# Where the query side's modulation is computed: 32 weight blocks moved from GpSimd and ScalarE to VectorE

## What was changed

The 32 blocks are now loaded by GpSimd's queue into two buffers in the place of xT, once xr has been made from it, and a VectorE instruction multiplies and sums each, in groups of 2 to 8 after the units `na_k` and `na_q`. The silu of `c` is kept in the place of the causal mask, so that it lives on; the bias table's subtractions on GpSimd come between the loads. The bias and the second gain follow the last group.

```diff
-        cb = place("cb", G + 16384, [P, 2, D])
+        cb = [place("cb0", 18432 + C_MASK, [P, D]), place("cb1", G + 16384, [P, D])]
-        pw = [place("pw0", G + 27184, [P, D]), place("pw1", G + 11264, [P, D])]
+        own_w = [place(f"own_w{b}", 21912 + D * b, [P, D]) for b in range(2)]
+OWN_STEPS = {("na_k", 0): 4, ("na_k", 1): 4, ("na_k", 2): 4, ("na_q", 0): 2, ("na_k", 3): 4, ("na_q", 1): 2, ("na_q", 2): 4, ("na_q", 3): 8}
+TAB_FROM = 8
 # GpSimd
-            def multiply_own(n):
-                pool.wait_ge(pw_in[n % 2], 16 * (n // 2 + 1))
-                pool.tensor_tensor(pw[n % 2][:, :], pw[n % 2][:, :], cb[:, 0, :], ALU.mult).then_inc(pw_mul, 1)
...
             for i in range(FT):
-                multiply_own(OWN_EARLY + i)
-
                 pool.wait_ge(a_h, i + 1)
...
-            pool.wait_ge(tab_in, 16)
-            for h in range(NA_HEADS):
-
-                pool.tensor_tensor(tab[:, h, :], cst[0:T2, C_WIN:C_WIN + T1], tab[:, h, :], ALU.subtract).then_inc(tab_done, 1)
+            for n in range(OWN_BLOCKS):
+                if n == 0:
+                    pool.wait_ge(xr_done, KT)
+                if n >= 2:
+                    pool.wait_ge(own_done, n - 1)
+                pool.dma_start(own_w[n % 2][:, :], t["w_mod"][2 * KT + n]).then_inc(own_in[n % 2], 16)
+                h = n - TAB_FROM
+                if 0 <= h < NA_HEADS:
+                    if h == 0:
+                        pool.wait_ge(tab_in, 16)
+                    pool.tensor_tensor(tab[:, h, :], cst[0:T2, C_WIN:C_WIN + T1], tab[:, h, :], ALU.subtract).then_inc(tab_done, 1)
 # ScalarE
-            def sum_own(n):
-
-                act.wait_ge(pw_mul, n + 1)
-                b = 2 * KT + n
-                act.activation(pw[n % 2][:, :], pw[n % 2][:, :], ACT.Copy, accum_out=mod_sum[:, b:b + 1]).then_inc(pw_sum, 1)
-                if n + 2 < POOL_BLOCKS:
-                    load_own(n + 2)
...
 # VectorE
-            dve.wait_ge(pw_sum, POOL_BLOCKS)
-            bias_mod(0, MOD_BLOCKS, 0).then_inc(mod_vec, 1)
+            bias_mod(0, 2 * KT, 0).then_inc(mod_vec, 1)
...
+                    dve.wait_ge(own_in[n % 2], 16 * (n // 2 + 1))
+                    b = 2 * KT + n
+                    v_.tensor_tensor_reduce(out=own_junk[:, :], in0=own_w[n % 2][:, :], in1=cb[0][:, :], scale=1.0, scalar=0.0,
+                                            op0=ALU.mult, op1=ALU.add, accum_out=mod_sum[:, b:b + 1]).then_inc(own_done, 1)
+
             for n, (name, i) in enumerate(HEAD_UNITS):
                 na_raw(name, i)
                 if n:
                     na_scale(*HEAD_UNITS[n - 1])
                 split_next(name, i)
+                if n < len(HEAD_UNITS) - 1:
+                    own_steps(OWN_STEPS[name, i])
             na_scale(*HEAD_UNITS[-1])
+            own_steps(OWN_STEPS[HEAD_UNITS[-1]])
+            dve.wait_ge(own_done, OWN_BLOCKS)
+            bias_mod(2 * KT, MOD_BLOCKS, 2 * KT).then_inc(mod_vec, 1)
+            dve.wait_ge(mod_vec, 7)
+            v_.scalar_tensor_tensor(gain2, modv[:, 4 * KT:5 * KT], 1.0, vec[:, V_N2:V_N2 + KT], ALU.add, ALU.mult).then_inc(mod_vec, 1)
```

More of the change, by code:

```diff
@@ L145 @@
 CTX_FROM = 10
-POOL_BLOCKS = MOD_BLOCKS - 2 * KT
-MOD_EARLY, OWN_EARLY = 10, 10
+OWN_BLOCKS = MOD_BLOCKS - 2 * KT
+MOD_EARLY = 10
+OWN_STEPS = {("na_k", 0): 4, ("na_k", 1): 4, ("na_k", 2): 4, ("na_q", 0): 2, ("na_k", 3): 4, ("na_q", 1): 2, ("na_q", 2): 4, ("na_q", 3): 8}
+TAB_FROM = 8
 def program(nc, t, out):
@@ L245, in program @@
         r_q = place("r_q", G + 26144, [P, T1])
-        cb = place("cb", G + 16384, [P, 2, D])
+        cb = [place("cb0", 18432 + C_MASK, [P, D]), place("cb1", G + 16384, [P, D])]
         wm = place("wm", G + 22912, [P, 2, D])
-        pw = [place("pw0", G + 27184, [P, D]), place("pw1", G + 11264, [P, D])]
+        own_w = [place(f"own_w{b}", 21912 + D * b, [P, D]) for b in range(2)]
+        own_junk = place("own_junk", G + 4096, [P, D], BF16)
         mod_junk = place("mod_junk", G + 28464, [P, D], BF16)
@@ L365, in program @@
             "ms_ps", "ms_max", "ms_exp", "ms_rden", "ms_norm", "mp_ps", "mp_sb", "mo_ps", "om_h", "om_l"))
-        pw_in, pw_mul, pw_sum = [sem(f"pw_in{b}") for b in range(2)], sem("pw_mul"), sem("pw_sum")
+        own_in, own_done = [sem(f"own_in{b}") for b in range(2)], sem("own_done")
         silu_c, wm_in, mod_done, mod_vec = sem("silu_c"), [sem(f"wm_in{b}") for b in range(2)], sem("mod_done"), sem("mod_vec")
@@ L477, in _ @@
                     pool.wait_ge(x_new, X_BEFORE["mix"] + 4)
-                    pool.dma_start(cb[:, :, :].rearrange("p k n -> p (k n)"), t["cb"]).then_inc(cb_in, 16)
+                    for b in range(2):
+                        pool.dma_start(cb[b][:, :], t["cb"][:, D * b:D * b + D]).then_inc(cb_in, 16)
                 add_square("q", k, acc_q[:, :], sq_x[:, k % 2, :])
-            def multiply_own(n):
-                pool.wait_ge(pw_in[n % 2], 16 * (n // 2 + 1))
-                pool.tensor_tensor(pw[n % 2][:, :], pw[n % 2][:, :], cb[:, 0, :], ALU.mult).then_inc(pw_mul, 1)
[L485 to L493, removed]
+            for k in range(KT):
                 add_square("f", k, acc_f[:, :], sq_x[:, k % 2, :])
             for i in range(FT):
-                multiply_own(OWN_EARLY + i)
                 pool.wait_ge(a_h, i + 1)
@@ L506, in _ @@
             pool.wait_ge(mod_done, len(MOD_STEPS))
-            pool.wait_ge(pw_sum, POOL_BLOCKS)
             pool.wait_ge(hc_l, KT)
@@ L704, in _ @@
             load_mod(1)
-            load_own(0)
-            load_own(1)
             for i in range(1, 4):
@@ L712, in _ @@
                     rstd("q", r_q[:, :], bank(7, T1), 6)
-                    act.wait_ge(cb_in, 16)
-                    act.activation(cb[:, :, :], cb[:, :, :], ACT.Silu).then_inc(silu_c, 1)
+                    act.wait_ge(cb_in, 32)
+                    act.activation(cb[0][:, :], cb[0][:, :], ACT.Silu)
+                    act.activation(cb[1][:, :], cb[1][:, :], ACT.Silu).then_inc(silu_c, 1)
                     act.preload_act_table_set("natural_log_exp_and_others")
@@ L745, in _ @@
             split_next("mem_q", 0)
-            sum_own(0)
             split_next("mem_q", 1)
@@ L750, in _ @@
             load_mod(3)
-            sum_own(1)
             mem_v(0)
@@ L755, in _ @@
             mem_probs(0)
-            sum_own(2)
             split_next("mem_q", 2)
@@ L763, in _ @@
             load_mod(4)
-            sum_own(3)
             split_next("mem_q", 3)
-            sum_own(4)
             mem_out(1)
@@ L771, in _ @@
             split_next("mem_v", 2)
-            sum_own(5)
             mem_probs(3)
@@ L778, in _ @@
             load_mod(5)
-            sum_own(6)
             for i in range(4):
@@ L789, in _ @@
                 split_next("mem_o", i)
-                if i < 3:
-                    sum_own(OWN_EARLY - 3 + i)
                 if i == 0:
@@ L809, in _ @@
                 act.activation(a_hi[:, i, :], ff[:, i % 2, :], ACT.Copy).then_inc(a_h, 1)
-                sum_own(OWN_EARLY + i)
                 b = 1 + (MOD_EARLY + i + 1) // 2
@@ L1151, in mod_step @@
                         dve.wait_ge(mod_done, j)
-                    v_.tensor_tensor_reduce(out=mod_junk[:, :], in0=wm[:, b % 2, :], in1=cb[:, vector, :], scale=1.0, scalar=0.0,
+                    v_.tensor_tensor_reduce(out=mod_junk[:, :], in0=wm[:, b % 2, :], in1=cb[vector][:, :], scale=1.0, scalar=0.0,
                                             op0=ALU.mult, op1=ALU.add,
@@ L1284, in _ @@
             v_.scalar_tensor_tensor(gain1, modv[:, KT:2 * KT], 1.0, vec[:, V_N1:V_N1 + KT], ALU.add, ALU.mult).then_inc(mod_vec, 1)
-            v_.scalar_tensor_tensor(gain2, modv[:, 4 * KT:5 * KT], 1.0, vec[:, V_N2:V_N2 + KT], ALU.add, ALU.mult).then_inc(mod_vec, 1)
+            dve.wait_ge(mod_vec, 5)
+            v_.tensor_tensor(gain1, gain1, vec[:, V_FIN:V_FIN + KT], ALU.mult).then_inc(mod_vec, 1)
             dve.wait_ge(mod_vec, 6)
-            v_.tensor_tensor(gain1, gain1, vec[:, V_FIN:V_FIN + KT], ALU.mult).then_inc(mod_vec, 1)
-            dve.wait_ge(mod_vec, 7)
             dve.wait_ge(rstd_done, FACTORS["e2"])
@@ L1327, in na_scale, with own_steps @@
                                             ALU.mult, ALU.mult).then_inc(hn_done, 1)
+            own_at = [0]
+            def own_steps(count):
+                for _ in range(count):
+                    n = own_at[0]
+                    own_at[0] += 1
+                    if n == 0:
+                        dve.wait_ge(hq_done, KT)
+                    else:
+                        dve.wait_ge(own_done, n)
+                    dve.wait_ge(own_in[n % 2], 16 * (n // 2 + 1))
+                    b = 2 * KT + n
+                    v_.tensor_tensor_reduce(out=own_junk[:, :], in0=own_w[n % 2][:, :], in1=cb[0][:, :], scale=1.0, scalar=0.0,
+                                            op0=ALU.mult, op1=ALU.add, accum_out=mod_sum[:, b:b + 1]).then_inc(own_done, 1)
```

(5 more changed lines are left out.)

## The program it belongs to

```python
def adaln(cond, w_mod, b_mod):           # w_mod: 1024 x 6144
    return jnp.split(jax.nn.silu(cond) @ w_mod + b_mod, N_MOD, axis=-1)

sh1, sc1, g1, sh2, sc2, g2 = adaln(c[:, None, :], p['w_mod'], p['b_mod'])
csh1, csc1, ... = adaln(c_ctx[None, None, :], p['w_mod'], p['b_mod'])
h  = modulate(rms_norm_2(x, p['norm1']), sh1, sc1)       # before the projections
hc = modulate(rms_norm_2(xc, p['norm1']), csh1, csc1)
q, k, v, kc, vc = ...                                    # projections of h and hc
y = neighbourhood_attention(q, k, v, kc, vc, rpb) @ w_o
x = x + g1 * y                                           # after the attention
x = x + g2 * conv_ffn(modulate(rms_norm_2(x, p['norm2']), sh2, sc2), ...)
```

## Where the time went without the edit

| stretch, us | what runs | PE | DVE | ACT | POOL | DMA share |
|---|---|---|---|---|---|---|
| 280 to 320 | memory attention | 31.70 | 31.85 | 17.55 | 13.20 | 0.70 |
| 320 to 360 | memory attention | 35.71 | 22.91 | 16.89 | 7.34 | 0.42 |
| 400 to 450 | gated units | 46.51 | 50.00 | 28.01 | 44.13 | 0.80 |
| 450 to 500 | gated units | 44.62 | 48.27 | 29.20 | 47.39 | 0.83 |
| 620 to 660 | projections | 40.00 | 11.01 | 14.27 | 8.13 | 0.20 |
| 660 to 700 | projections | 40.00 | 9.86 | 11.14 | 0.00 | 0.22 |

### Profiler output for the unedited kernel

One profiled execution on the slowest core, in us unless ns is written; L12 is line 12 of the kernel. 1 busy time (PEld: TensorE's weight loads), 2 busy tenths in 40 slices (PEclk: granted clock), 3 DMA queues, 4 the chain that ended last, 5 costly groups with the idle time before them and its releaser, 6 DMA issues.

```text
span 891.2 us, 14906 instructions; the slowest of 8 cores (878.0 to 891.2 us)
## 1 busy us (share of the span) xinstructions
PE 831.4 (93%) x6242; PEld 781.5 (88%) x6242; DVE 575.2 (65%) x772; ACT 428.0 (48%) x633; POOL 235.5 (26%) x151
## 2 busy tenths in 40 slices
PE   5899999999899878999998889999999999999797
PEld 4799999999899777999988889999999968999774
DVE  4726866545675767679999996677231265466765
ACT  5735445447656424565555555455432153223243
POOL 0000000002421213338889993125100000012400
PEclk9999999999899988999999999999999999999899
DMA  9723233234549636568887865464222094996533
GB/s 267 266 97 142 96 124 142 113 142 142 185 145 320 210 110 236 190 236 270 296 276 264 270 242 177 166 217 139 95 96 95 1 313 159 282 334 233 193 106 142
DMA packets 27539, 167.76 MB, mean 188 GB/s; under 512 B 3056, under 2 KB 3696, under 8 KB 11120
## 3 DMA queue, kind: packets, MB, share of 16 engines
q1 hardware_dynamic: 19872, 136.82, 42.9%
q10 hardware_dynamic: 7200, 26.32, 9.8%
q0 software_dynamic: 400, 3.67, 1.6%
HBM read 166.54 MB, written 0.26 MB: 187 GB/s over the span
## 4 chain that ended last, share of the span: by engine, by line
PE 51%; DVE 20%; ACT 8%; issue 7%; DMA 6%; POOL 6%; ACTq 1%; SPq 1%; DVEq 0%; POOLq 0%
PE ps L1441 11%; PE ps L1442 10%; PE ps L1443 10%; PE ps L1492 8%; DVE w_lo L962 8%; ACT w_hi L541 5%; DMA w_raw<-w 3%; DVE mod_junk L1152 3%; DVE ff L1242 2%; DVE gc L1412 2%; PE ps L1837 2%; DMA cb<-cb 2%; PE ps L1818 2%; POOL a_lo L499 1%; PE ps L1604 1%
## 5 line engine op out<-in xcount | busy, mean ns | idle before, releaser
L962 DVE TENSOR_TENSOR w_lo<-w_raw,w_hi 128x2048 fp32r<-128x2048 f32 (+2 forms) x95 | 235.1, 2476 | 120.8 <-ACT w_hi L541 110.6
L541 ACT ACTIVATE w_hi<-w_raw 128x2048 fp32r<-128x2048 f32 (+1 forms) x93 | 175.8, 1890 | 93.1 <-PE ps L1443 71.6
L1441 PE MATMUL ps<-xf_hi,w_hi 128*128 128x256 f32 x352 | 100.7, 286 | 14.1 <-DVE ft L1236 13.4
L483 POOL TENSOR_TENSOR pw<-pw,cb 128x1024 f32<-128x1024 f32 x32 | 93.2, 2915 | 66.6 <-DMA pw<-w_mod 66.5
L1443 PE MATMUL ps<-xf_hi,w_lo 128*128 128x256 f32 x352 | 99.3, 282 | 0.0
L1442 PE MATMUL ps<-xf_lo,w_hi 128*128 128x256 f32 x352 | 99.3, 282 | 0.0
L1492 PE MATMUL ps<-hf,w_raw 128*128 128x98 f32 x704 | 82.8, 282 | 6.1 <-DVE nt L1399 6.1
L1492 PEld LDWEIGHTS ps<-hf,w_raw 128*128 128x128 f32 x704 | 82.3, 198 | 6.6 <-issue 6.6
L1441 PEld LDWEIGHTS ps<-xf_hi,w_hi 128*128 128x128 f32 x352 | 66.5, 189 | 17.7 <-DVE w_lo L962 16.5
L1441 PE MATMUL ps<-xg_hi,w_hi 128*128 128x256 f32 (+1 forms) x256 | 74.1, 289 | 0.0
L1442 PE MATMUL ps<-xg_lo,w_hi 128*128 128x256 f32 (+1 forms) x256 | 73.7, 288 | 0.0
(11 more groups left out here) (341 smaller groups left out, 2306.0 us busy)
## 6 DMA issues: line engine op xcount, KB each, us to landing
w_raw<-w SPq DMA_DIRECT2D x122, 1024.0 KB, 6.5
pw<-w_mod ACTq DMA_DIRECT2D x32, 512.0 KB, 4.7
wm<-w_mod ACTq DMA_DIRECT2D x16, 512.0 KB, 7.0
w_raw<-w SPq DMA_DIRECT2D x4, 768.0 KB, 4.4
xall<-xall SPq DMA_DIRECT2D x4, 512.0 KB, 11.8
tab<-rpb POOLq DMA_DIRECT2D x1, 1536.0 KB, 12.0
cst<-cst SPq DMA_DIRECT2D x1, 1186.0 KB, 15.8
x<-x SPq DMA_DIRECT2D x1, 1088.0 KB, 18.7
```

The source lines that it names most:

```text
L483: pool.tensor_tensor(pw[n % 2][:, :], pw[n % 2][:, :], cb[:, 0, :], ALU.mult).then_inc(pw_mul, 1)
L541: act.activation(whi[j % SPLIT_SLOTS][:, 0:cols], raw[SLOT[n]][:, 0:cols], ACT.Copy).then_inc(w_hi, 1)
L962: return v_.tensor_tensor(to, full, high.bitcast(F32), ALU.subtract)
L1441: mm(o, w_h, x_h, start=first, stop=False, **kw)
```

## Measured

The kernel now needs 3.6% more time.

The changed kernel takes 922.35 us (median of 10 runs, 918.01 us the lowest). The kernel before took 889.46 us beside it. The ratio is 1.0365, with a 95% interval of 1.034 to 1.039: 33 us slower, outside the predicted range of 871 to 902 us. The profiled execution's slowest core has a span of 920.6 us.

What follows compares the result with a forecast made beforehand. VectorE was taken to bound the kernel where the gated units run. From 888.7 us, 12 (gated units) and 6 (memory attention) came off and 14 (late heads) was added: 884.7 us, between 871 and 902.

Steps and rivals of the forecast that it cites:

- The gain: Gated units and memory attention: without GpSimd's multiplications, most TensorE idle time goes, 12 us and 6 us.
- its 6.7 us of VectorE against 5.75 us of TensorE: Gated units: VectorE's cycle of about 6.7 us falls to 5.3, under the 5.75 us a unit needs of TensorE.
- The delay: Projections: 32 blocks at 3.25 us through two buffers end near 726 us, so the heads start 14 us late.
- the 8 us: Projections: the first load and VectorE's own work between add some 8 us to the 32 blocks.
- The late heads and TensorE's waits: Projections into heads: the heads' late start costs 14 us, and TensorE's earlier waits lie inside the same delay.
- The strongest way to the other side: Projections: GpSimd's loads take 6.5 us, a block 4.0, heads about 38 us late, 909 us; slower by over 0.3%: chance 0.35.

## Afterwards

### Why the prediction was wrong

**The cause of the outcome.** The change moved 32 steps, each a multiply-and-sum of a 512 KB block that has just been loaded, into VectorE's program in the projections, in front of work that TensorE waits for. That stretched the projections from 102.0 to 136.2 us on the median core. The last pause then let TensorE's clock fall to half, and the 16 heads took 68.0 instead of 37.4 us. Together 64.7 us were lost against 34.6 us won before the projections. With all 32 steps kept but only two blocks loaded the kernel took 854.1 us, so the loads are behind both losses. With the last pause filled with dummy matmuls it took 890.4 us, so 32 us are the cost of that one pause to the clock. About 8 us more of the clock's cost lie inside the projections: on the median core TensorE worked 15.4 us of them at half clock, and its waits make up 25.2 of the 34.2 us. A pause of 11.3 us put into the kernel before took it to 930 to 933 us, with the heads at 67.9 us.

**The gain: GpSimd's multiplications and VectorE's instructions slow each other, and without them 12 us come back in the gated units and 6 us in the memory attention.** Right in mechanism, half in size: 23.2 and 13.3 us came back. With the multiplications cut to one column and their loads and sums left in place the kernel before took 853.8 us, so it was the multiplications. VectorE's 256-column product fell from 1,900 to 418 ns. The step that failed is the size: TensorE's idle time was taken for the gain. Its matmul records last 0.28 us but start 0.12 us apart, so a short stall hides under the records before it. The wait rows showed 13.4 us; the distance from unit to unit showed more: 139.5 us over 21 intervals are 6.64 us a unit before, 116.3 us are 5.54 us after. The prediction had the better figure at hand: its 6.7 us of VectorE against 5.75 us of TensorE make 21 us over 22 units. In the memory attention the clock also added to the loss. In two stretches of the kernel before TensorE was busy for 4.5 and 5.7 of 10 us, and its clock fell (busy PE, PEld, DVE, ACT, POOL, granted clock, DMA share, GB/s):

```profile
310.00:320.00 10.00, 4.50 (x14) 3.38 (x13) 9.96 (x9) 2.50 (x4) 4.69 (x2) 0.75 0.61 176
...
340.00:350.00 10.00, 5.71 (x37) 5.50 (x36) 8.88 (x7) 5.78 (x11) 4.99 (x3) 0.78 0.65 226
```

After the change the clock stayed full in this stage on seven of the eight cores; on the slowest core it fell once, to 0.83 from 290 to 300 us. The Trainium skill (SBUF — State Buffer, "SBUF: two separate sides") says that VectorE, when it reads two SBUF inputs, and a GpSimd instruction that reads SBUF share a port pair under an exclusive lock: whichever starts first holds it for its whole instruction, and the other fully blocks. The trace agrees. VectorE's 256-column product, which began after a multiplication of GpSimd had begun, took up to 2.64 us; its multiply-and-sum of 1024 columns, which mostly began just before one, kept its length beside it (1,208 ns in the mean, 1,238 after the change).

**The delay: a load takes 5 us, so a block costs 3.25 us; the first load and VectorE's own work add 8 us; the heads start 14 us late, and TensorE's earlier waits lie inside this delay.** The pace within a group was right: the loads took 4.6 us, and the steps of the second group start 3.25 to 3.52 us apart. The failed term is the 8 us. From the first issue to the end of the last step went 130.5 us, against 32 x 3.25 = 104 us: 26.5 us in which the stream stood still or ran slow, where the sum had 8. When a group was done, VectorE turned to copies and splits that waited for TensorE and ScalarE, both buffers stood full, and GpSimd issued nothing; once this lasted 17.3 us. A load that ran beside a 1 MB weight load took up to 10.0 us. GpSimd's issues with the idle time before them (start us, us, [idle]):

```profile
612.07 0.57 POOL L508 DMA_DIRECT2D own_w<-w_mod  x1 [6.79 <-DVE small L1312]
...
670.24 0.57 POOL L508 DMA_DIRECT2D own_w<-w_mod  x1 [17.30 <-DVE small L1312]
```

So the delay of the loads did not swallow TensorE's earlier waits, it grew with them. Each engine's wait stopped the other: VectorE waited 45.6 us for blocks, TensorE 28 us for VectorE and ScalarE (slowest core). The projections lost 34.2 us, not 14. With half the bytes in each load they lost 18.8 us; with the last 8 steps taken out of them 25.4 us.

**The late heads and TensorE's waits were priced at their length alone.** This is the step that missed most: nothing in the sum stood for the clock, which cost 30.5 us in the heads. The kernel before had the warning in its clock row, the two stretches in the memory attention. The heads are thin work for TensorE: 32 matmuls in 5 us at full clock, against 44 or 45 in the projections. In the kernel before they began at full clock and kept it. In the changed kernel they began at half clock, and on all eight cores it came back only 1.1 to 4.0 us before the last value product, with the first matmuls of the dense unit behind them. The Trainium skill (TensorE: Matmul & The Clock Gate, "What's actually happening") says that the half clock, 1.2 GHz, is the default state and activity releases it. The rows at 0.50 and 1.00 show these two levels, and in the dense units the clock came back; the heads' own matmuls, with TensorE busy in 5.00 of 5 us, did not release it.

**The strongest way to the other side** in the prediction, loads of 6.5 us from GpSimd's queue and 909 us, did not happen as told: the loads took 4.6 us. The time ended on that side through gaps between groups and the clock. The error of 38 us is also less than its parts: a gain undersized by 17 us hides some of the 20 us missed in the projections and the 30.5 us missed in the heads.

### What to carry to other kernels

A wait ahead of thin work can cost what the clock loses through all of that work, here 30.5 us, and not only its own length: look for stretches in the clock row that already fall, and keep TensorE busy, with dummy matmuls if need be, into a stage that cannot win its clock back. Work fed by loads costs nothing in an engine's free time as long as its data are there; put in order ahead of a copy that another engine waits for, with two buffers, it holds up both engines and its own load stream. What contention costs TensorE is read from the distance between the same instruction of two units, not from idle times behind overlapping records.

### What the runs showed of the hardware that was not expected

- Short pauses were followed by half clock in the heads. With each load of the changed kernel halved to 256 KB, a wait of 1.6 us ahead of the first head (core 0) was followed by half clock and heads of 67.2 us; in another execution of that kernel two of eight cores seem to have kept their clock. With the last 8 steps done between the heads, a wait of 1.32 us was followed by it; TensorE had been busy for 3.72 us of the 5 us stretch into which most of this wait falls. Waits of up to 8.4 us amid the dense projections were followed by half clock too, but there it was full again while the projections ran.
- The heads did not win the clock back by themselves. 25 core profiles had them at half clock from at most 1 us behind their first value product: 8 of the changed kernel, 8 with half the bytes, 8 with the pause put into the kernel before, and 1 with the pause not wholly filled. In all 25 it stayed until 1.1 to 4.1 us before the last value product, where matmuls of the next dense unit stand between, and the heads took 66 to 70 us. In the 31 profiles that began them at full clock and had no loads between, they took 37.4 or 37.5 us.
- GpSimd's loads. 512 KB took 3.4 us at the least and 4.2 to 4.6 us in the median of a core; 256 KB took 2.7 us and 3.0 to 3.2 us. The Trainium skill (DMA: Bandwidth & Descriptors, "Anatomy of one DMA — SWDGE (gpsimd) path") gives 2.0 us and the bytes over 436 GB/s, which makes an estimate of 3.2 and 2.6 us: the least values (3.4 to 3.7 and 2.7 to 3.0 us by core) come near it, and the medians, with all cores loading, lie 1.0 to 1.4 and 0.4 to 0.6 us above.
